# Fetching three of six query-weight slabs ahead of an expert gather

## What was changed

Slabs 2, 3 and 4 of the query weight no longer go into the ring. They are issued together, as soon as all matmuls ahead of this stage are done, into three free places of the arena (tiles 16 to 19, 20 to 23 and 70 to 73). Slabs 5, 6 and 7 and the first two slabs of the next weight go into the two ring slots as before, each when the slab that its slot held is used; slab 5 now follows slab 1, and slab 6 follows slab 0. The matmuls read each slab from where it lies. Each load also waits until the load two before it has landed, since the landing semaphores are shared.

```diff
+    aside = {RING + j: s.arena[:, o * T:(o + 4) * T] for j, o in enumerate((16, 20, 70))}
+
+    def landed(j):
+        return s.slab_ready[(first + j) % RING], ((first + j) // RING + 1) * 16
+
+    def place(j):
+        return aside[j] if j in aside else s.ring[:, (first + j) % RING, 0:kt * width]
+
     def on_sync(sync):
-        for j in range(slabs):
-            slab = first + j + RING
+        sync.wait_ge(s.units_done.sem, unit0)
+        for j in aside:
+            sync.wait_ge(*landed(j - RING))
+            sync.dma_start(place(j), s.I["w2_q"][j]).then_inc(landed(j)[0], 16)
+        in_slot = {(first + j) % RING: j for j in range(RING)}
+        for j in range(RING + len(aside), slabs + RING):
+            slab = first + j
             i = max(k for k in range(len(PLAN)) if s.first_slab[k] <= slab)
             name, k_tiles, columns = PLAN[i]
-            sync.wait_ge(s.units_done.sem, unit0 + 2 * (j + 1))
+            sync.wait_ge(s.units_done.sem, unit0 + 2 * (in_slot[slab % RING] + 1))
+            sync.wait_ge(*landed(j - RING))
             sync.dma_start(s.ring[:, slab % RING, 0:k_tiles * columns], s.I[name][slab - s.first_slab[i]]).then_inc(s.slab_ready[slab % RING], 16)
+            in_slot[slab % RING] = j
 
     def on_pe(pe):
         def weights(t, k):
-            w = s.ring[:, (first + t // 2) % RING, 0:kt * width].rearrange("p (k n) -> p k n", k=kt)
+            w = place(t // 2).rearrange("p (k n) -> p k n", k=kt)
             return w[:, k, t % 2 * P:(t % 2 + 1) * P]
```

## The program it belongs to

```python
def peer(n, w_q, sub_keys_1, sub_keys_2, expert_u, expert_v):
    xt = n.reshape(-1, PEER_CHUNK, d)          # chunks of 128 tokens
    def chunk(xc):
        q = (xc @ w_q).reshape(PEER_CHUNK, PEER_HEADS, 2, PEER_HALF)
        s1 = jnp.einsum('thd,hnd->thn', q[:, :, 0], sub_keys_1)
        s2 = jnp.einsum('thd,hnd->thn', q[:, :, 1], sub_keys_2)
        v1, i1 = lax.top_k(s1, PEER_TOPK)
        v2, i2 = lax.top_k(s2, PEER_TOPK)
        ...                                    # top 16 of the 256 pair sums
        g = jax.nn.softmax(top_s, axis=-1)
        u_sel = jnp.take(expert_u, idx, axis=0)
        act = jax.nn.gelu(jnp.einsum('thkd,td->thk', u_sel, xc))
        v_sel = jnp.take(expert_v, idx, axis=0)
        return jnp.einsum('thk,thkd->td', g * act, v_sel)
```

## Where the time went without the edit

| | |
|---|---|
| time, median of 3 runs | 3946.71 us (3945.88 to 3951.5) |
| profiled execution, span | 3943.6 us |
| PE busy | 3594.8 us (91%) |
| DVE busy | 2283.3 us (58%) |
| ACT busy | 1487.4 us (38%) |
| POOL busy | 1248.7 us (32%) |
| expert gathers (L3203) | 512 issues, 536.90 MB, first at 1615.1 us, last issued at 2916.8 us |
| HBM read over the span | 785.73 MB |

### Its profile

The page is one execution under the profiler, slowest core; times in us unless marked ns, Lnnn a source line. Parts: engine busy times, 40 slices in busy tenths (PEclk is TensorE's granted clock), DMA queues, the critical chain, the costliest instruction groups (busy, mean ns, idle before and its releaser), DMA issues. The chain is left out here.

```text
span 3943.6 us, 39308 instructions
## 1 busy us (share of the span) xinstructions
PE 3594.8 (91%) x14310; PEld 2392.8 (61%) x14310; DVE 2283.3 (58%) x4202; ACT 1487.4 (38%) x3070; POOL 1248.7 (32%) x842
## 2 busy tenths in 40 slices
PE   9989998999999999998687777778779999999999
PEld 7856686788788778643232232233238666678887
DVE  4773533766746373576777777677751863253161
ACT  1233243543232552244444444445443553433231
POOL 0012352454410014233333333333322222244443
PEclk9999999999999999999999999999999999999999
DMA  3211231225622222699999999999972111122222
GB/s 125 91 60 58 75 129 43 86 96 207 236 75 96 99 89 94 269 421 421 418 412 422 421 405 421 421 399 421 421 297 106 50 63 54 64 87 96 89 98 81
DMA packets 113677, 790.36 MB, mean 200 GB/s; under 512 B 13072, under 2 KB 13264, under 8 KB 21840
## 3 DMA queue, kind: packets, MB, share of 16 engines
q0 software_dynamic: 73728, 536.90, 32.9%
q1 hardware_dynamic: 39760, 250.97, 17.8%
HBM read 785.73 MB, written 2.10 MB: 200 GB/s over the span
## 5 line engine op out<-in xcount | busy, mean ns | idle before, releaser
L3113 PE MATMUL bank<-arena 128*128 128x512 f32 x1984 | 963.7, 613 | 245.4 <-ACT arena L3168 224.9
L3113 PEld LDWEIGHTS bank<-arena 128*128 128x128 f32 x1984 | 349.2, 191 | 825.0 <-issue 804.0
L3216 DVE SCALAR_TENSOR_TENSOR arena<-arena,bank 128x1024 f32<-128x1024 f32 x512 | 624.7, 1220 | 343.8 <-DMA arena<-in_experts,arena 341.4
L999 PE MATMUL bank<-rounded,weights_hi 128*128 128x512 f32 (+1 forms) x2056 | 798.0, 388 | 24.3 <-DVE rounded L1099 7.3
L938 POOL TENSOR_TENSOR weights_lo<-weight_ring,weights_hi 128x1024 fp32r<-128x1024 f32 (+3 forms) x219 | 512.0, 2339 | 949.5 <-ACT weights_hi L1027 949.3
L1001 PE MATMUL bank<-rounded,weights_lo 128*128 128x512 f32 (+1 forms) x2056 | 792.6, 385 | 0.0
L1000 PE MATMUL bank<-rounded,weights_hi 128*128 128x512 f32 (+1 forms) x2056 | 792.3, 385 | 0.0
L3203 POOL DMA_INDIRECT arena<-in_experts,arena x512 | 481.7, 941 | 853.6 <-PE bank L3113 709.0
L1027 ACT ACTIVATE weights_hi<-weight_ring 128x1024 fp32r<-128x1024 f32 (+3 forms) x271 | 270.0, 996 | 723.0 <-PE bank L1001 721.1
L999 PEld LDWEIGHTS bank<-rounded,weights_hi 128*128 128x128 f32 x2056 | 387.7, 189 | 109.7 <-issue 22.9
L1001 PEld LDWEIGHTS bank<-rounded,weights_lo 128*128 128x128 f32 x2056 | 387.5, 188 | 77.8
(11 more groups left out here) (466 smaller groups left out, 4555.1 us busy)
## 6 DMA issues: line engine op xcount, KB each, us to landing
arena<-in_w_ada SPq DMA_DIRECT2D x48, 512.0 KB, 8.2
weight_ring<-in_w_up SPq DMA_DIRECT2D x22, 1024.0 KB
weight_ring<-in_w_down SPq DMA_DIRECT2D x8, 1408.0 KB
weight_ring<-in_w_ga SPq DMA_DIRECT2D x8, 1024.0 KB
weight_ring<-in_w_gb SPq DMA_DIRECT2D x8, 1024.0 KB
weight_ring<-in_w_q SPq DMA_DIRECT2D x8, 1024.0 KB
arena<-in_experts,arena POOLq DMA_INDIRECT x512
weight_ring<-in_w_mlp1a SPq DMA_DIRECT2D x8, 1024.0 KB
```

Of the source, the lines that this page charges most:

```text
L999: pe.matmul(out, hi[:, k - k0, :], x.hi(k), start=first, stop=False)
L3113: mm = pe.matmul(total[:, half * T:(half + 1) * T], diag[:, j, :], rows[:, j, D + half * T:D + (half + 1) * T], start=i % SLOTS == 0, stop ...
L3216: dve.scalar_tensor_tensor(row, row, 1.0, tokens(i // SLOTS), ALU.mult, ALU.mult, accum_out=dots[:, i:i + 1]).then_inc(s.dotted.sem, 1)
```

## On the chip

The kernel needs nearly the same time, 0.14% less.

| | before | after |
|---|---|---|
| time, median of 21 runs each | 3947.81 us (3945.29 to 3954.9) | 3941.65 us (3937.73 to 3949.42) |
| ratio after / before | | 0.9986, 95% interval 0.998 to 0.9991 |
| profiled execution, span | 3943.6 us | 3941.7 us |
| first to last gather issue, same execution | 1301.70 us | 1294.25 us |
| the rest of the span | 2641.9 us | 2647.5 us |

The kernel is faster by 0.14%, about 5.5 us by the ratio, with an interval of 3.6 to 7.9 us. The last two lines of the table are worked out from the timeline: the first gather was issued at 1615.08 and the last at 2916.78 us before, at 1617.62 and 2911.87 us after. The gather stage became 7.45 us shorter.

A forecast was written before the change was run, and what follows sets the result against it. The prediction took the DMA engines to bound the gather stage from the first gather on; 7.5 us of DMA work removed minus 2 us of new idle time gave 5.5 us off, so 3941 us, range 3937.5 to 3946.5.

The forecast's parts named there:

- Slabs and gathers share one DMA rate: Gather stage: slab bytes come out of the gather's bandwidth; three slabs moved ahead shrink its DMA work by 7.5 us.
- Early loads issued about 1592 us, landed about 1602 us: Before the gather: three slabs, issued when the last output-projection matmul ends, land well ahead of the first gather, delaying nothing.
- TensorE paces the opening rows: First gathered rows: TensorE releases rows 9 and 10 3.43 us apart, against 2.49 us of DMA each.
- Slabs 5 and 6 fill most of the hole: Opening rows: slabs 5 and 6, issued near 1630 us, fill most of the DMA hole that slabs 2 and 3 filled.
- About 2 us of the 7.5 lost to new idle DMA time: Opening rows, slab 4 gone too: about 2 us of new DMA idle time while TensorE paces, leaving 5.5 us gain.
- Nothing else moves: Outside the gather: no transfer grows, matmuls read the same data elsewhere, and nothing behind the stage has slack against the gain.
- The opposite outcome that was feared: Query products: TensorE's shortage lasts through most, saved bandwidth turns idle, time about 3948 us; no separate chance given.

The follow-up runs named there:

- the places alone: Slabs 2, 3 and 4 in the change's arena places, every slab issued at the moment of the kernel before: stage 1302.38 us, ratio to that kernel 0.9996.
- one slab ahead: The change with one arena place instead of three, only slab 2 fetched early: stage 1299.74 us, program 3949.2 us in one run.

## Afterwards

### Why the prediction was right, and where its steps missed

**The main cause.** The kernel became 0.14% faster because 3.1 MB of query weights left a stage whose length is set by DMA work, and went into a stretch just before it in which the DMA engines moved only 2 GB/s. At the stage's own rate of 421 to 423 GB/s a slab takes 2.49 us, three take 7.5 us; the time from the first to the last gather issue fell from 1301.70 to 1294.25 us, by 7.45 us. With the three slabs in the new places but fetched at the old moments it was 1302.38 us, and with all three requested at once about 5 us after the first gather issue it was 1301.51 us. So it is the moment at which the bytes move, and neither the places nor the earlier readiness of the weights. This is what the forecast of 3941 us rested on; 3941.65 us were measured. That the two lie so close is in part luck: the forecast allowed 5.5 us for what the stage would gain, and the stage gained 7.45 us.

**Slabs and gathers share one DMA rate: right.** They are issued by different engines, SyncE and GpSimd, and yet, where DMA is the limit, a slab in the stage costs the gather its own bytes: three slabs less shortened the stage by 3 x 2.48 us, and the sum stays at 421 to 423 GB/s with six slabs in the stage and with three. The Trainium skill says so in "DMA: Bandwidth & Descriptors", section "Issuing engines are not separate DMA queues": transfers run on the same 16 engines and interleave, whichever engine started them. The trace agrees: 422 GB/s in sum in the changed kernel from 1800 to 1840 us, 421 before.

**Early loads issued about 1592 us, landed about 1602 us: missed, without effect.** The prediction took the semaphore in the code for what releases the loads. They were issued from 1601.85 us on, 7.9 us after the end of the last matmul that they wait for, together with TensorE's first query product, which PE's sequencer released at L940, the line that opens a block of instructions. The waits of the DMA queue in the kernel after (total, times, longest) show the same releaser:

```profile
SPq L940 <- PEq L940: 15.3, 1, 15.3
...
SPq L3055 <- DMA arena<-in_w_q: 5.6, 1, 5.6
```

The boundary between two blocks of instructions stood in front of the loads, and TensorE reached it only after small matmuls that ended at 1601.41 us. The second line is the wait of slab 4 for slab 2, which shares its landing semaphore. The first gather was issued at 1617.62 us. Windows of 5 us (the last column is GB/s) show when the slabs moved:

```profile
1602.62:1607.62 5.00, 4.54 (x41) 4.38 (x40) 4.20 (x12) 0.55 (x2) 0.00 (x0) 1.00 0.96 346
1607.62:1612.62 5.00, 4.63 (x39) 4.31 (x38) 4.63 (x19) 0.55 (x2) 0.00 (x0) 1.00 0.80 287
1612.62:1617.62 5.00, 5.00 (x17) 2.89 (x16) 4.51 (x18) 0.12 (x1) 0.00 (x0) 1.00 0.00 0
```

So the slabs had landed by about 1612.6 us. The margin was about 5 us instead of the 13 us that the prediction counted on. That the loads would delay nothing held: the first gather followed the first query product by 15.79 us, and by 15.78 us before.

**TensorE paces the opening rows: right, and longer than the prediction said.** It had named the rows that are requested 3.43 us apart. In fact TensorE paces some 94 us. In five kernels with different DMA work (before, with the change, with the places alone, with one slab ahead, with slabs 5 to 7 cut to a sixteenth) gathers 16, 24, 32 and 36 are issued at the same moments after the first within 0.02 us. Even gather 64, 160.5 us after the first, comes within 0.01 us with the change and with slabs 5 to 7 cut as well. With five slabs crowded into some 20 us behind the first gather issue a gather is up to 6 us late, and by gather 36 that is down to 0.7 us. What the DMA engines carry in that time shows only in how far they fall behind: in the kernel before, gather 37 comes at 100.5 us after the first, in the changed kernel at 96.0 us. That the DMA engines bound the stage from the first gather onward, as the prediction began, was therefore wrong for its opening; a busy share of 1.01 there only says that they had a backlog.

**Slabs 5 and 6 fill most of the hole: right.** With slabs 5 to 7 cut to a sixteenth, the stage was 2.02 us shorter than with the change, and not shorter by the 7.0 us of DMA work taken away, and 2.1 MB less moved in 30 us of the opening. Of the three only slab 7 counted, from which 2.33 us of DMA work had been taken. The issue moments give the size of the hole, as an estimate: gather 16 is issued 45.9 us after the first, and 16 rows of 2.49 us need 39.8 us, which leaves 6.1 us, room for two slabs and 1.1 us more. From gather 16 to 36 a row is asked for every 2.42 us, faster than DMA delivers, so no further room opens there.

**About 2 us of the 7.5 lost to new idle DMA time: mis-sized.** The window from 1660 to 1680 us shows 394 GB/s with the change against 422 before, which is 1.3 us of idle and fits the 1.1 us above. At gather 72 the changed kernel was 6.80 us ahead and at gather 128, the first of the second tile of tokens, 6.95 us, so 0.5 to 0.7 us of the 7.5 was lost by then; at the end it was 7.45 us ahead. Over the whole stage the term measures about nothing where the prediction took 2 us off; its sum of 5.5 us should have been 7.5 us for the stage. Some of what came back shows between 340 and 400 us after the first gather, where both kernels have a dip in the DMA rate: 404 GB/s before, 408 with the change, about 0.6 us less idle. Its cause was not isolated, and half a us is within the scatter of the stage: the three kernels with all six slabs in it took 1301.5 to 1302.4 us. Nor is it shown that such idle time is always given back; with one slab ahead 1.96 us of its 2.49 us came out. The forecast and the measured time are both some 6 us below the kernel before, but the interval of the ratio, 3.6 to 7.9 us, holds 5.5 and 7.45 alike; only the timelines tell them apart.

**Nothing else moves: right, but it scatters.** The rest of the span, outside the first to the last gather issue, was 2641.9 us before and 2647.5 us with the change. It was 2647.5 us with the places alone, 2644.9 us with three slabs at once inside the gather, 2647.7 us with one slab ahead and 2644.8 us with slabs 5 to 7 cut. The kernel before has the lowest of six, but no cost of the change is shown by it: with the places alone, where the stage gains nothing, the program took 0.9996 of the time of the kernel before (0.9987 to 1.0005). Of the difference between the first two, 2.3 us had arisen by the last output-projection matmul (started at 1591.29 us before, 1593.57 us after), ahead of the whole change, and 3.0 us lie behind the last gather. Part of these 3.0 us shows in TensorE's granted clock (the column before the last two) between two loads that mark the same work, of the kernel before:

```profile
3041.00:3090.00 49.00, 46.24 (x469) 33.98 (x470) 39.53 (x72) 30.69 (x69) 13.79 (x6) 0.97 0.16 52
```

and of the kernel after, where that work took some 3 us more:

```profile
3036.00:3089.00 53.00, 50.26 (x473) 36.76 (x474) 40.36 (x73) 30.58 (x69) 14.18 (x6) 0.90 0.14 48
```

Both means lie between the two levels of the clock, 1.2 and 2.4 GHz (0.5 and 1.0 in this column); 0.90 instead of 0.97 goes with the 3 us, and why it was lower was not looked into. That the two profiled spans differ by only 1.9 us, a third of the difference of the medians, fits the scatter of single executions: the 21 times of the kernel before spread over 9.6 us, those after over 11.7 us.

**The opposite outcome that was feared,** TensorE's shortage turning the saved DMA time into idle time, did happen when slabs 5 and 6 were taken away. It hardly happened to the three slabs of the change, since slabs 5 and 6 stayed to fill all but about 1 us of the opening.

### What to carry to other kernels

In a stage that DMA bounds, count the bytes that could move in an idle stretch beside it; here each was worth its time at the stage's rate, though another engine issued it. Ask of each load whether it falls where another engine sets the pace: there it is free, and moving it away gains nothing (here 2 of the 3 slabs that stayed), while a backlog of DMA work from such a stretch has to be paid for as soon as DMA is the limit again. For a gain near the scatter of the program, compare the stage's length in the traces, by the same instruction at both ends.

### What the runs showed that was not expected

A load written at the head of the next stage's queue waited not only for its semaphore but for the block boundary: it was issued 7.9 us after the end of the last matmul it needed, when TensorE had finished the block in front. And the opening of the gather, paced by TensorE, agreed to 0.02 us, 94 us after the first gather, in five executions with different DMA loads, while the rest of the program scatters by up to 5.8 us.
